# A feed-forward block whose norm root is applied behind the gate product, with new places for two blocks' mixer steps

**Profiler page.** One profiled execution on the slowest core, in us unless ns is written; L12 is line 12 of the kernel. 1 busy time (PEld: TensorE's weight loads), 2 busy tenths in 40 slices (PEclk: granted clock), 3 DMA queues, 4 the chain that ended last, 5 costly groups with the idle time before them and its releaser, 6 DMA issues.

```text
span 2223.9 us, 28960 instructions
## 1 busy us (share of the span) xinstructions
PE 2159.3 (97%) x11206; PEld 2049.3 (92%) x11206; DVE 1481.0 (67%) x2300; ACT 1043.4 (47%) x1406; POOL 357.7 (16%) x359
## 2 busy tenths in 40 slices
PE   8998999999999999999999999999999999999997
PEld 4556899999999999999999999999999999999996
DVE  8688555768567658876666576576668885665444
ACT  5354442556445454554443655444555454432232
POOL 6234100000112103431010001101103401100001
...
GB/s 256 246 290 178 129 105 122 106 121 122 105 150 188 121 142 172 180 177 114 114 177 114 114 107 137 113 118 180 114 141 159 183 124 106 114 146 125 121 120 63
DMA packets 200551, 317.66 MB, mean 143 GB/s; under 512 B 97184, under 2 KB 131616, under 8 KB 200160
## 3 DMA queue, kind: packets, MB, share of 16 engines
...
q0 software_dynamic: 128, 0.23, 0.0%
...
## 4 chain that ended last, share of the span: by engine, by line
PE 87%; DVE 8%; ACT 2%; POOL 1%; issue 1%; DMA 0%; SPq 0%; POOLq 0%; DVEq 0%; ACTq 0%
PE acc L1073 26%; PE acc L1075 26%; PE acc L1074 26%; PE acc L1169 5%; PE acc L1181 1%; DVE w_hl L1280 1%; DVE rstd L1406 1%; DVE act_hl L1280 1%; POOL tmp L753 1%; PE acc L1203 1%; DVE x_acc L1280 1%; PE acc L1194 1%; PE acc L1193 1%; ACT act_hl L1046 0%; DVE c1t L1280 0%
## 5 line engine op out<-in xcount | busy, mean ns | idle before, releaser
L1073 PE MATMUL acc<-act_hl,w_hl 128*128 128x416 f32 x2448 | 867.0, 354 | 12.5 <-DVE act_hl L1280 8.5
L1075 PE MATMUL acc<-act_hl,w_hl 128*128 128x416 f32 x2448 | 854.5, 349 | 0.0
L1074 PE MATMUL acc<-act_hl,w_hl 128*128 128x416 f32 x2448 | 854.4, 349 | 0.0
L1280 DVE TENSOR_TENSOR w_hl<-w_raw,w_hl 128x1024 fp32r<-128x1024 f32 x416 | 514.5, 1253 | 52.4 <-ACT w_hl L850 51.6
L1073 PEld LDWEIGHTS acc<-act_hl,w_hl 128*128 128x128 f32 x2448 | 461.0, 188 | 24.2 <-DVE act_hl L1280 12.7
L1074 PEld LDWEIGHTS acc<-act_hl,w_hl 128*128 128x128 f32 x2448 | 461.8, 189 | 2.1 <-issue 1.8
L1075 PEld LDWEIGHTS acc<-act_hl,w_hl 128*128 128x128 f32 x2448 | 460.8, 188 | 1.2
L850 ACT ACTIVATE w_hl<-w_raw 128x1024 fp32r<-128x1024 f32 x416 | 430.2, 1051 | 66.4 <-DMA w_raw<-in_w_ffn 64.5
L1280 DVE TENSOR_TENSOR x_acc<-x_acc,acc 128x416 f32<-128x416 f32 x480 | 267.3, 583 | 184.0 <-PE acc L1075 179.6
L753 POOL TENSOR_TENSOR tmp<-tmp 128x416 f32<-128x416 f32 x117 | 151.2, 1293 | 1383.1 <-ACT tmp L861 1154.4
L1073 PE MATMUL acc<-ff_hl,w_hl 128*128 128x416 f32 x880 | 313.6, 356 | 10.9 <-issue 7.6
...
## 6 DMA issues: line engine op xcount, KB each, us to landing
...
```

Source lines behind the costliest of these rows:

```text
L1073: pe.matmul(out, w(0), x(0), start=first, stop=False)
L1074: pe.matmul(out, w(0), x(1), start=False, stop=False)
L1075: return pe.matmul(out, w(1), x(0), start=False, stop=last)
L1280: return v.tensor_tensor(out, x, y, op)
```

**Timings so far.**

| what | value |
|---|---|
| median of 3 runs | 2226.02 us (2222.0 to 2229.61) |
| profiled execution | 2225.65 us, span 2223.9 us |
| TensorE (PE) busy | 2159.3 us, 97% |
| VectorE (DVE) busy | 1481.0 us, 67% |
| ScalarE (ACT) busy | 1043.4 us, 47% |
| GpSimd (POOL) busy | 357.7 us, 16% |
| granted TensorE clock | 0.99 |

**Task.**

```python
def _layer(x, conv_buf, lru_h, ssm_re, ssm_im, p):
    h = _rmsnorm(x, p['norm_mix'])
    z = h @ p['w_in']                       # 1024 -> 512 (xl) + 512 (gl) + 512 (us)
    xc, new_conv = _causal_conv(xl, conv_buf, p['conv_w'], p['conv_b'])
    hl, new_lru = _rglru(xc, lru_h, ...)    # gated linear recurrence over time
    y_lru = hl * gelu(gl)
    ys, new_re, new_im = _s5(us, ssm_re, ssm_im, ...)   # 32 groups of a diagonal state space
    g = gelu(ys)
    y_ssm = g * sigmoid(g @ p['ssm_w_glu'] + p['ssm_b_glu'])
    mix = concat([_rmsnorm(y_lru, p['norm_lru_out']), _rmsnorm(y_ssm, p['norm_ssm_out'])])
    x = x + mix @ p['w_out']                # 1024 x 1024
    h2 = _rmsnorm(x, p['norm_ffn'])
    ff = silu(h2 @ p['w_gate']) * (h2 @ p['w_up'])      # 1024 -> 2816, twice
    x = x + ff @ p['w_down']                # 2816 -> 1024
```

**Change tried.** Block 0's rows for the feed-forward are `x * norm_ffn` in high and low parts, without the norm's root. Rows 0 to 5 are written while the last `out` product, turned so that each of its eight steps is reported, reads the mixer's rows. The step `n2` of block 0 stands behind the first gate product. VectorE multiplies each gate product of block 0 by the root (a tile `rstd2` of its own), ScalarE takes the silu from there, and GpSimd multiplies the result by the root once more, for the up product. A table of Sqrt is loaded ahead of the wait of every root. `FIRST` from its middle on, `SECOND`, `TURNING` and `EARLY_US` have other places; the same steps stand in them, but for `h2`, which has three steps in `FIRST` and not four, and `n2`. The end of `FIRST` before:

The diff without the lists:

```diff
@@ -110,6 +110,8 @@
         for place, step in enumerate(order):
             out += [step] if step else []
+            if (b, place) == (0, 0):
+                out.append(("n2", 0, 0))
             if b:
                 out += [(kind, b - 1, j) for at, (kind, j) in LEAVING if at == place]
@@ -229,7 +231,7 @@
 
 H_ROWS = [(k, b) for k, b, j in STEPS if k in ("h1", "h2", "e1") and j == 0]
-H_AT = {n: i * KD for i, n in enumerate(n for n in H_ROWS if n[0] != "e1")}
+H_AT = {n: i * KD for i, n in enumerate(n for n in H_ROWS if n != ("h2", 0) and n[0] != "e1")}
 HL_AT = {n: i * KD for i, n in enumerate(n for n in H_ROWS if n not in (("h1", 0), ("h1", 1)))}
@@ -280,6 +282,7 @@
         U5 = top[0]
         u5_wide = [sb(f"u5_wide{i}", [P, GE, W5 - 2]) for i in range(2)]
+        rstd2 = at("rstd2", [P, T], F32, U5)
         u5_own = [at(f"u5_own{i}", [P, GE, C5], F32, U5 + 4 * i * GE * C5) for i in range(KL)]
@@ -394,6 +397,7 @@
         gate_full, up_full, dn_full = sem("gate_full"), sem("up_full"), sem("dn_full")
         gate_free, up_free, dn_free = sem("gate_free"), sem("up_free"), sem("dn_free")
+        mix_read, gate_act, gate_scaled = sem("mix_read"), sem("gate_act"), sem("gate_scaled")
         early_full, early_free = sem("early_full"), sem("early_free")
         next_in, gelu_done = sem("next_in"), sem("gelu_done")
@@ -470,13 +474,14 @@
         def root_of(step):
 
-            return rstd1[:] if step[:2] in (("n1", 1), ("n1", AHEAD)) else rstd[:, 0:width(step[1])]
+            return {("n1", 1): rstd1, ("n1", AHEAD): rstd1, ("n2", 0): rstd2}.get(step[:2], rstd)[:, 0:width(step[1])]
 
         def first_sq(b, k):
...
 
         H_PARTS = ((0, 1), (2, 3), (4, 5), (6, 7))
+        RAW_PARTS = (range(0, 6), (6,), (7,))
 
         def table_of(gt):
@@ -766,6 +771,10 @@
                 elif kind == "out" and j >= 2:
                     sum_up("n2", b, j - 1)
+                elif kind == "gate" and b == 0:
+                    po.wait_ge(gate_act, j + 1)
+                    po.tensor_tensor(f_g[:, j % 2, 0:width(0)], f_g[:, j % 2, 0:width(0)], rstd2[:, 0:width(0)], ALU.mult)\
+                      .then_inc(gate_scaled, 1)
                 elif kind == "sq2" and b:
                     sum_up("n2", b, KD - 1)
@@ -862,9 +871,14 @@
             def root(step):
 
+                act.preload_act_table(ACT.Sqrt)
                 bank, tk = wait_m(act, step), width(step[1])
                 act.activation(root_of(step), acc[:, bank, 0:tk], ACT.Sqrt, bias=sm(EPSC), scale=1.0 / (NCH[step[0]] * P))\
                    .then_inc(m_freed(step), 1)
+
+            def scaled_silu(j):
+                act.wait_ge(gate_free, j + 1)
+                act.activation(f_g[:, j % 2, 0:T0], f_g[:, j % 2, 0:T0], ACT.Silu).then_inc(gate_act, 1)
 
             def hidden_hi(c):
@@ -954,10 +968,17 @@
                             act.wait_ge(sq_done, SQ_AT[("n1", 1)] + k + 1)
                             act.activation(rows1[:, k, 0:tk], rows1[:, k, 0:tk], ACT.Copy, scale=v1(G_MIX + k)).then_inc(h_made, 1)
+                    if (kind, b) == ("h2", 0):
+                        for k in RAW_PARTS[j]:
+                            act.wait_ge(mix_read, min(k + 1, KD - 1))
+                            wait_row(act, 0, k)
+                            act.activation(act_hl[0][:, k, 0, 0:tk], x_acc[0][:, k, 0:tk], ACT.Copy, scale=v1(G_FFN + k)).then_inc(h_hi, 1)
+                        continue
                     for k in H_PARTS[j] if (kind, b) in HL_AT else ():
                         act.wait_ge(h_made, h_at(kind, b) + k + 1)
                         act.activation(act_hl[b % 2][:, k, 0, 0:tk], tmp[:, 4 + k % 2, 0:tk], ACT.Copy).then_inc(h_hi, 1)
                 elif kind == "e1":
+                    act.wait_ge(next_in, 32)
                     for k in H_PARTS[j]:
                         act.activation(act_hl[0][:, k, 0, 0:tk], ahead[:, k, 1, 0:tk], ACT.Copy, scale=v1(G_MIX + k)).then_inc(h_hi, 1)
@@ -1056,10 +1077,14 @@
                 elif kind in ("n1", "nl", "ns", "n2", "nf"):
                     root(step)
+                    if step == ("n2", 0, 0):
+                        scaled_silu(0)
                 elif kind == "gate":
                     c = chunk(b, j)
-                    if c == 0:
-                        act.wait_ge(p_done, GP)
+                    if b == 0:
+                        if j:
+                            scaled_silu(j)
+                        continue
                     act.wait_ge(gate_full, c + 1)
                     if c >= 2:
@@ -1229,6 +1254,14 @@
                     bank = m_bank(step)
                     ready = (lambda k: pe.wait_ge(nrm_lo, 2 * KL * b + k + 1)) if j == 0 else None
+                    if (b, j) == (0, KD - 1):
+                        for k in range(KD):
+                            ins = three(acc[:, bank, 0:tk], lambda s: w_hl[UNIT[step] % RING][:, s, k * P:(k + 1) * P],
+                                        lambda s: act_hl[0][:, k, s, 0:tk], k == 0, k == KD - 1)
+                            if k < KD - 1:
+                                ins.then_inc(mix_read, 1)
+                        ins.then_inc(m_full, 1)
+                        continue
                     product(acc[:, bank, 0:tk], UNIT[step], 0, hidden_x(b), KD, ready).then_inc(m_full, 1)
                 elif kind == "gate":
@@ -1405,6 +1438,15 @@
                 v.reciprocal(root_of(step), root_of(step)).then_inc(rstd_done, 1)
 
+            def scaled_gate(j):
+                if j == 0:
+                    v.wait_ge(p_done, GP)
+                    v.wait_ge(rstd_done, NORM_N[("n2", 0)] + 1)
+                v.wait_ge(gate_full, j + 1)
+                if j >= 2:
+                    v.wait_ge(ff_lo, j - 1)
+                tt(f_g[:, j % 2, 0:T0], acc[:, GATE, 0:T0], rstd2[:, 0:T0], MUL).then_inc(gate_free, 1)
+
             def h_lo_split(kind, b, k):
                 v.wait_ge(h_hi, split_at(kind, b) + k + 1)
@@ -1515,11 +1557,21 @@
                 elif kind in ("n1", "nl", "ns", "n2", "nf"):
                     reciprocal_root(step)
+                    if step == ("n2", 0, 0):
+                        scaled_gate(0)
                 elif kind in ("h1", "h2"):
                     if (kind, b) in (("h1", 0), ("h1", 1)):
                         continue
+                    if (kind, b) == ("h2", 0):
+                        for k in RAW_PARTS[j]:
+                            v.wait_ge(h_hi, split_at(kind, b) + k + 1)
+                            stt(act_hl[0][:, k, 1, 0:tk], x_acc[0][:, k, 0:tk], v1(G_FFN + k), act_hl[0][:, k, 0, 0:tk].bitcast(F32),
+                                MUL, SUB).then_inc(h_lo, 1)
+                        continue
                     n = NORM_N[("n1" if kind == "h1" else "n2", b)]
                     gain = G_MIX if kind == "h1" else G_FFN
+                    if (kind, b, j) == ("h1", AHEAD, 0):
+                        v.wait_ge(x_in[AHEAD % 2], 16 * ((AHEAD + 1) // 2))
                     v.wait_ge(rstd_done, n + 1)
                     for m, k in enumerate(H_PARTS[j]):
@@ -1532,6 +1584,7 @@
                     for k in H_PARTS[j]:
                         v.wait_ge(h_hi, split_at(kind, b) + k + 1)
+                        v.wait_ge(sq_done, SQ_AT[("n1", b)] + k + 1)
                         stt(act_hl[0][:, k, 1, 0:tk], ahead[:, k, 1, 0:tk], v1(G_MIX + k), act_hl[0][:, k, 0, 0:tk].bitcast(F32), MUL, SUB)\
                             .then_inc(h_lo, 1)
@@ -1630,9 +1683,14 @@
                         row = x_acc[b % 2][:, k, 0:tk]
                         stt(row, row, v1(G_FIN + k), rstd[:, 0:tk], MUL, MUL).then_inc(y_done, 1)
+                elif kind == "gate" and b == 0 and j:
+                    scaled_gate(j)
                 elif kind == "up":
                     c = chunk(b, j)
-                    v.wait_ge(gate_free, c + 1)
+                    if b == 0:
+                        v.wait_ge(gate_scaled, c + 1)
+                    else:
+                        v.wait_ge(gate_free, c + 1)
                     v.wait_ge(up_full, c + 1)
                     tt(f_g[:, c % 2, 0:tk], f_g[:, c % 2, 0:tk], acc[:, UP, 0:tk], MUL).then_inc(up_free, 1)
```

(8 more changed lines are left out.)

**Forecast.** TensorE was taken to bound the kernel behind block 0's gap, so 3.5 us won there reach the end, with perhaps 1 us more from the Sqrt load and gate passes hidden: 2221 us, range 2212 to 2229.

**After the run.** The changed kernel takes 2211.49 us, the median of 4 runs (2208.86 to 2211.54); the kernel before, timed beside it, has a median of 2226.81 us. The profiled execution took 2211.54 us. Executions of one kernel differ by some us: the 20 of the kernel before that were timed beside the experiments lie between 2221.29 and 2226.57 us, with a median of 2224.57 us, and the experiments are compared with these.

What follows compares the result with a forecast made beforehand.

Steps and rivals of the forecast that it cites:

- the part that was priced at nearly nothing: Blocks 1 and 2: the new places can win only little, as TensorE hardly waits there; no size given.
- The gap ahead of block 0's feed-forward: Last output product to first up product, 16.5 us: 4.5 us lost waiting, of which 3.5 us come back.
- The wait of about 1 us: Block 0's gate product still waits about 1 us, as ScalarE does a block 1 gelu before the last two raw rows.
- the work in the gap: TensorE's work before block 0's first up product: 1.7 + 5.75 + 4.5 = 12 us of the 16.5.
- the gate's extra passes hide inside the products: 22 gates: a VectorE pass of about 0.59 us and a GpSimd pass each, inside the 4.5 us product beside it.
- The prediction's way to slower: Longer gate chain behind VectorE's weight splits holds back half of 22 gates by 1.2 us: 13 us lost, 2234 us.
- Block 0's opening: Start of block 0, TensorE idle 13 of 175 us: reordering can go either way by a few us.
- The 1 us that the earlier load of the Sqrt table was to give: At the mixer's norms, the earlier Sqrt table load may give about 1 us more, an estimate.

**Why the prediction was wrong, and where it was right.**

**The main cause was the part that was priced at nearly nothing.** 2221 us were predicted and 2211.49 measured. Of the 15.3 us won (from 2226.81), 9 to 13 come from the new places of block 2's and block 3's steps in block 1's feed-forward: put alone into the kernel before, they took it from 2224.57 to 2211.86 us; with the places of the kernel before put back into block 1 of the changed kernel, that took 2220.72 us. The clearest case is one down product that waited 4.57 us for the low part of its rows, which stood in VectorE's queue behind a scan and a state space step that TensorE did not wait for; moving those two and one step after them took the kernel from 2224.57 to 2217.4 us (by the interval of the ratio, 4 to 10 us less). That much of the cause is shown by itself. For the rest only the waits of block 1 are known: TensorE is idle there for 8.9 us with the three steps moved and for 5.1 with all the new places, because waits for weight splits on VectorE (5.6 to 3.0 us) and for a sum on GpSimd (2.1 to 0.7 us) are shorter. Which of the moves shorten them was not tried.

**The step that failed: "the new places can win only little in blocks 1 and 2, where TensorE hardly waits".** The one window of a feed-forward that the prediction reads, 199.44 of 200 us busy, lies in block 0; for blocks 1 and 2 it gives none. Block 1's own window had TensorE idle for 13.6 us of 438: waits of 4.6, 3.0 and 2.1 us and some of about 1 us. After the change it is idle for 6.0 us. The list of waits over the whole program shows these waits in its sums, without their place; a window by block would have placed them.

**A stall costs more than its length.** The prediction counted idle time alone. Windows of the kernel before around the wait of 4.57 us (busy us of TensorE, its weight loads, VectorE, ScalarE and GpSimd, then the granted clock):

```profile
916.00:920.00 4.00, 3.43 (x19) 3.07 (x17) 3.87 (x9) 2.97 (x5) 2.44 (x3) 1.00 0.97 316
920.00:924.00 4.00, 0.00 (x0) 0.03 (x1) 3.92 (x6) 0.62 (x1) 3.62 (x4) 0.71 0.72 190
924.00:928.00 4.00, 4.00 (x12) 3.82 (x13) 3.00 (x4) 0.55 (x1) 3.79 (x4) 0.50 0.49 156
928.00:932.00 4.00, 4.00 (x27) 3.95 (x25) 1.76 (x3) 0.25 (x2) 0.56 (x1) 0.94 0.00 0
```

In the 4 us behind it TensorE ran at 0.50, the lower level of 1.2 GHz. The first twelve matmuls of the waiting product took 4.30 us (924.00 to 928.30); with the three steps moved the same twelve took 2.24 us (914.14 to 916.38). That is 2.1 us beyond the 4.57, 6.7 together, and agrees with the 7.2 us that moving those three steps brought. In all of block 1, 7.6 us less idle and 3.5 us less busy time make the 11 us by which the changed kernel is faster there.

**The gap ahead of block 0's feed-forward was priced too small, 3.5 us for 5.3.** The prediction took root and reciprocal out of the chain between the last output product and the first up product. That mechanism holds: 16.5 us became 11.1, with no idle time left in it. Two terms were off. The wait of about 1 us that was expected for the last two raw rows (the rows without the norm's root) does not exist: ScalarE writes them from 274.06, while the gate product is in its first six rows. And the work in the gap was counted at 12 us where 11.1 are measured, since durations of overlapping matmuls were added: the four of the sum of squares take 1.07 us (277.17 to 278.24), not 1.7.

**That the gate's extra passes hide inside the products holds only with the new places.** With raw rows and the gate's passes, but with the mixer's places of the kernel before, the time was 2232.12 us: TensorE waited 7.2 us in block 0's feed-forward, 4.6 of them for VectorE and 2.6 for a sum on GpSimd. The prediction's way to slower had the gate's passes late behind the weight splits, 1.2 us at every second gate, for 2234 us. What happened is the reverse: two mixer steps and a weight split stood behind a gate pass for which VectorE waited idle for 2.69 us, and three waits of 3.2, 2.6 and 1.1 us make up nearly all of the idle time; that the numbers are close is luck. With the changed kernel's own orders these waits are gone: TensorE waits 0.3 us there. So the raw rows shorten the gap by 5 us and, as the changed kernel has them, cost nothing behind it. Little of that is seen at the end: with the old places in block 1 the changed kernel is only 0.1% faster than the kernel before (0.9989, 0.998 to 0.9998).

**Block 0's opening gave nothing, as allowed for.** It was called uncertain by a few us. TensorE is idle 11 us instead of 13 between 30 and 205 us, but one wait behind that, in the product of the state space gate `glu`, is longer (4.9 us against 2.5). The last output product ended at 267.10 and 270.37 us in the two profiled executions with the new order, and between 264.11 and 266.51 in the four with the old one. If anything the new order is later, and that would hide what the shorter gap brings; with 2 to 3 us between executions of the same code this stays open. The 1 us that the earlier load of the Sqrt table was to give is not seen: with that load and the old order the product ended at 266.26 us, against 264.11 to 266.51 without it.
